# Last group of a chunked state-space layer: the order of the output parts around the last tanh and the last chunk

**Profile.** How to read it: one execution, slowest core, us unless ns; L and a number is a source line. 1 busy time by engine, 2 the same in 40 slices (tenths; PEclk the granted TensorE clock), 3 DMA queues, 4 the chain that set the end, 5 groups by cost and what they waited for, 6 DMA issues and landing times.

```text
span 2190.9 us, 27655 instructions
## 1 busy us (share of the span) xinstructions
PE 2144.7 (98%) x9998; PEld 1699.1 (78%) x9998; DVE 1282.7 (59%) x2112; ACT 780.2 (36%) x1023; POOL 88.9 (4%) x130
## 2 busy tenths in 40 slices
PE   7999999999999999999999999989999999999999
PEld 5887877778787778777788888768877778776787
DVE  5567767677777767678752323262237777566333
ACT  5232424323242423334441212352234446554211
POOL 0000000000000000000000000000000001100000
PEclk9999999999999999999999999999999999999999
DMA  6555556555555655555463423433332322012332
GB/s 214 168 152 164 175 153 177 151 146 168 167 164 158 177 151 164 159 156 181 157 226 106 154 96 132 143 103 105 96 88 67 101 75 87 34 58 67 126 115 96
DMA packets 213856, 294.44 MB, mean 134 GB/s; under 512 B 16074, under 2 KB 150114, under 8 KB 212642
## 3 DMA queue, kind: packets, MB, share of 16 engines
q1 hardware_dynamic: 200722, 256.12, 38.1%
q0 software_dynamic: 8624, 29.04, 4.8%
q10 hardware_dynamic: 4448, 8.45, 1.1%
HBM read 273.51 MB, written 20.05 MB: 134 GB/s over the span
## 4 chain that ended last, share of the span: by engine, by line
PE 95%; DVE 2%; ACT 1%; DMA 1%; issue 1%; ACTq 0%; POOL 0%; DVEq 0%; SPq 0%; POOLq 0%
PE ps L2220 28%; PE ps L2221 28%; PE ps L2222 28%; PE ps L2308 2%; PE ps L2312 1%; PE ps L2549 1%; PE ps L2547 1%; PE ps L2569 1%; PE ps L2460 1%; PE ps L2290 1%; PE ps L2550 1%; PE ps L2560 0%; PE ps L2385 0%; PE ps L2292 0%; DMA vrows<-in_kv_a_norm_dram 0%
## 5 line engine op out<-in xcount | busy, mean ns | idle before, releaser
L2220 PE MATMUL ps<-hn_hi,w_hi 128*128 128x512 f32 x1280 | 517.8, 405 | 0.1
L2221 PE MATMUL ps<-hn_lo,w_hi 128*128 128x512 f32 x1280 | 505.6, 395 | 0.0
L2222 PE MATMUL ps<-hn_hi,w_lo 128*128 128x512 f32 x1280 | 505.5, 395 | 0.0
L1658 DVE TENSOR_TENSOR w_lo<-w_raw,w_hi 128x1024 fp32r<-128x1024 f32 x174 | 213.4, 1229 | 426.6 <-ACT w_hi L1047 425.1
L1047 ACT ACTIVATE w_hi<-w_raw 128x1024 fp32r<-128x1024 f32 x174 | 183.8, 1060 | 486.7 <-PE ps L2222 446.3
L1407 DVE TENSOR_TENSOR w_lo<-w_raw,w_hi 128x1024 fp32r<-128x1024 f32 x162 | 198.2, 1224 | 227.7 <-ACT w_hi L920 227.2
L920 ACT ACTIVATE w_hi<-w_raw 128x1024 fp32r<-128x1024 f32 x162 | 171.3, 1058 | 432.3 <-PE ps L2222 413.4
L2220 PEld LDWEIGHTS ps<-hn_hi,w_hi 128*128 128x128 f32 x1280 | 240.1, 188 | 62.6 <-DVE w_lo L1407 3.4
L2221 PEld LDWEIGHTS ps<-hn_lo,w_hi 128*128 128x128 f32 x1280 | 240.2, 188 | 60.7 <-issue 5.0
L2222 PEld LDWEIGHTS ps<-hn_hi,w_lo 128*128 128x128 f32 x1280 | 239.9, 187 | 58.8
L2220 PE MATMUL ps<-w_hi,y_hi 128*128 128x512 f32 x512 | 205.7, 402 | 7.5 <-DVE y_lo L1667 7.5
(11 more groups left out here) (366 smaller groups left out, 2690.3 us busy)
## 6 DMA issues: line engine op xcount, KB each, us to landing
ada_raw<-in_w_ada_dram SPq DMA_DIRECT2D x128, 384.0 KB, 3.4
w_raw<-in_ssm_w_in_dram SPq DMA_DIRECT2D x96, 512.0 KB, 4.6
w_raw<-in_ssm_w_in_dram SPq DMA_DIRECT2D x128, 256.0 KB, 4.2
w_raw<-in_w_in_dram SPq DMA_DIRECT2D x64, 512.0 KB, 3.9
w_raw<-in_ssm_w_out_dram SPq DMA_DIRECT2D x60, 512.0 KB, 3.9
csb<-cs_rows POOLq DMA_DIRECT2D x32, 512.0 KB, 6.8
w_raw<-in_w_out_dram SPq DMA_DIRECT2D x32, 512.0 KB, 3.9
y_rows<-yt POOLq DMA_DIRECT2D x8, 1024.0 KB, 4.7
```

What stands on the lines that cost most here:

```text
L1658: nc.vector.tensor_tensor(w_lo[:, slot, :], w_raw[:, slot, :], w_hi[:, slot, :].bitcast(F32), ALU.subtract).then_inc(lo_ready, 1)
L2220: nc.tensor.matmul(out_, a_hi, b_hi, start=start, stop=False)
L2221: nc.tensor.matmul(out_, a_hi, b_lo, start=False, stop=False)
L2222: return nc.tensor.matmul(out_, a_lo, b_hi, start=False, stop=stop)
```

**Timings so far.**

- median of three runs: 2194.42 us (2192.72 to 2194.52)
- the profiled execution's own time: 2192.71 us
- its span in the profile: 2190.9 us
- TensorE busy: 2144.7 us, 98% of the span
- VectorE busy: 1282.7 us, 59%
- ScalarE busy: 780.2 us, 36%
- TensorE waiting for the low parts of y: 7.5 us in 2 waits, the longest 4.2 us
- granted TensorE clock, 1010 to 1020 us: 1.00 of full speed

**Computes.**

```python
proj = h @ w_in                               # z, x, B, C, dt
z = proj[..., :D_INNER]
xbc = silu(causal_depthwise_conv(xbc, conv_w, conv_b))
y = ssd_chunked_scan(xs * dt[..., None], dt * a, bm, cm)
y = y + d_skip.reshape(g, r, 1) * xs
y = y.reshape(bsz, length, D_INNER) * silu(z)
y = rmsnorm(y, norm_g)
x = x + y @ w_out                             # 512 x 4096 times 4096 x 2048, float32
# then the second block: adaptive norm, w_in, recurrent and attention branches, w_out
```

**Change tried.** Three things. The parts of y's first two blocks (unit 0) are made ahead of the last tanh of z and its product on ScalarE and VectorE; the release of the output banks moves ahead with them and waits for one fewer z product. LAST_SCAN gets a ninth step, 13, behind the sum of the last chunk (step 12): ScalarE and VectorE make the parts of unit 8 there, ahead of the last chunk's collection (step 14). And two buffers of the memory map change places, so that the parts of unit 8 fall on the tanh's buffer and on others that are no longer read by then, in place of the decayed C and the triangular mask.

```diff
-LAST_SCAN = (1, 2, 4, 5, 7, 8, 10, 11)
+LAST_SCAN = (1, 2, 4, 5, 7, 8, 10, 11, 13)
...
-        tri = sb("tri", [P, P], F32, scope1)
         halves = sb("halves", [2, P], F32, scope1)
...
-        prep = sb("prep", [P, 3 * NT, HEADS], F32, scope1)
         silu_c = sb("silu_c", [P, KB], F32, scope1)
         th_c = sb("th_c", [P, KB], F32, scope1)
+        tri = sb("tri", [P, P], F32, scope1)
+        prep = sb("prep", [P, 3 * NT, HEADS], F32, scope1)
...
+        csb = sb("csb", [P, 2, HPG, Q], F32, scope_g)
         th = sb("th", [P, 2, 2, SEQ], F32, scope_g)
-        csb = sb("csb", [P, 2, HPG, Q], F32, scope_g)
...
# ScalarE
                     if prev and u == 0:
+                        if not cur:
+                            y_hi(0)
                         z_tanh(gp, 1)
...
                     if not cur and u in LAST_SCAN:
                         j = LAST_SCAN.index(u)
-                        y_hi(j)
+                        if j:
+                            y_hi(j)
                         out1_hi(0, j + AHEAD)
...
             act.wait_ge(yt_ready, GROUPS * NQ)
-            for j in range(Y_HALF // 2, Y_HALF):
+            for j in range(len(LAST_SCAN), Y_HALF):
...
# VectorE
                     if prev and u == 0:
+                        if not cur:
+                            dve.wait_ge(z_acc_freed, 2 * GROUPS - 1)
+                            dve.sem_inc(d_bank_freed, NT)
+                            y_lo(0)
                         z_silu(gp, 1)
-                        if not cur:
-                            dve.wait_ge(z_acc_freed, 2 * GROUPS)
-                            dve.sem_inc(d_bank_freed, NT)
...
                     if not cur and u in LAST_SCAN:
-                        y_lo(LAST_SCAN.index(u))
+                        if LAST_SCAN.index(u):
+                            y_lo(LAST_SCAN.index(u))
                         out1_lo(0, LAST_SCAN.index(u) + AHEAD)
...
-            for j in range(Y_HALF // 2, Y_HALF):
+            for j in range(len(LAST_SCAN), Y_HALF):
...
# TensorE
-            for u in range(Y_HALF // TKT, OUT1_UPP):
+            for u in range(len(LAST_SCAN), OUT1_UPP):
```

**Outcome.** Change in run time: -0.46%.

The changed kernel takes 2183.29 us (median of five runs, 2181.32 to 2185.05), the kernel before on the same chips 2193.34 us (five runs, 2192.14 to 2194.52). The ratio is 0.9954, 95% interval 0.9941 to 0.9967: about 10 us gained. The profiled execution took 2182.19 us, with a span of 2180.5 us, 10.4 less than before.

What follows compares the result with a forecast made beforehand. The prediction took TensorE, busy for 98% of the span, to bound the kernel. Its terms, 1.6 + 4.15 - 0.9 + 3.0 + 0.5 = 8.3 us gained, gave 2186.2 us, range 2183.6 to 2189.0.

Steps and rivals of the forecast that it cites:

- The first stop: At the projection's end, ahead of unit 0: y's low parts ready at about 1027.5 us, which gives 1.6 us.
- The first stop's clock: Behind the first stop: granted clock 0.64 over 4.8 us cost about 1.7 us; 0.5 of it counted as gained.
- The second stop: Behind the last chunk's sum, ahead of unit 8: TensorE's idle 4.15 us goes, and 3.0 us of clock come back.
- the loss: At units 9 and 10, whose parts come behind the square on ScalarE: 0.9 us allowed for what comes back.
- The shift of the later stages: Behind the two stops: the later stages shift with TensorE, with no size of its own.
- The way to the other side: Before the last skip: VectorE's extra work delays unit 9 by the saving, clock falls; about 2196.5 us; slower: chance 0.02.

**Why the prediction was wrong in its size.**

**The main cause.** TensorE stood idle twice for the low parts of y: where the projection ends, ahead of output unit 0, and behind the last chunk's sum, ahead of unit 8. Behind each stop it ran on a lowered clock. Putting the parts ahead of work that TensorE does not need took 3.32 us out of the first place and 6.22 us out of the second, 9.54 us of a span that shrank by 10.4. When nothing was moved and TensorE was merely kept busy with unread products during the stops, 1.54 and 2.70 us came back. So 4.2 of the 9.5 us were clock; the other 5.3 us were idle time, 6.0 us less 0.7 that came back behind the second stop.

**The first stop: nearly right in its idle time.** The forecast had the low parts ready at 1027.5 us and 1.6 us gained. They ended at 1027.45, and TensorE started 1.75 us earlier (1027.51 against 1029.26).

**The first stop's clock: the term that was mis-sized.** The forecast counted 0.5 of the 1.7 us at which it had priced the lowered clock there, since the stop was only halved. All of it came back: behind the 1.55 us of idle time that were left the granted clock was 1.00, where it had been 0.64 behind 3.32 us. With this part of the change alone the stretch from the projection's end to the first chunk's sum shrank by the same 3.32 us. The clock's share of it, 1.54 us by the kernel with the stops filled, is 1.0 us more than was counted. A partly shortened stop need not keep part of its clock cost.

**The second stop: right in its mechanism, and in its sum by luck.** The forecast had the stop of 4.15 us gone, with 3.0 us of clock back and 0.9 us lost in the next two units. The sum, 6.25 us, stands beside 6.22 measured, and 6.21 in the kernel with the ninth unit added and the first stop left as it was. But the clock gave 2.70 us, 0.3 less than it was priced at, and the loss was 0.7 us, 0.2 less; with unit 8 starting 4.2 us earlier behind the sum, the errors cancel. The loss has the cause that was forecast. The low parts of units 9 and 10 came behind the square and let these units start 0.33 and 0.18 us late, and behind each such wait the second product started 0.34 us after the first in place of 0.23.

**The shift of the later stages: not quite rigid.** The forecast let everything behind move with TensorE. It moved by 9.5 us up to the column sums of the squares and by 10.4 at the end. The difference of 0.9 us is the balance of granted clocks at untouched places, told below. One profile of each kernel does not show that it belongs to the change, and the runs of a kernel spread by more than it does (2181.32 to 2185.05).

**The sum.** 8.3 us were forecast, and 10.05 measured between the medians. The range ended at 2183.6 and the median lies at 2183.29. The mis-sized clock term makes 1.0 us of the difference, the most of any term; the other terms, partly against each other, make 0.2, and the rest is inside what the runs spread. A further 1.1 us lies in the start: the forecast counted down from 2194.42 us, the median of three runs of the kernel before, and five runs gave 2193.34.

**The way to the other side** in the forecast was that VectorE's extra work ahead of the last skip would make unit 9 wait for as long as was saved, at a lowered clock. That work, 2.6 us, fitted into the 2.54 us in which VectorE had been waiting, to within an overlap of 0.1: the skip starts 0.02 us behind the sum, as before, and the clock stayed at 1.00.

**What to carry to other kernels.**

A stop of the engine that sets the time is priced as its idle time plus the slow stretch behind it: here 3.3 us of idle time dragged 1.5 us behind it, and 4.2 us dragged 2.7. Read the granted clock behind each stop before sizing what its removal is worth, and when a stop is only shortened, let the range reach from none of the slow stretch to the whole of it. Where engines that feed it wait for the same event as it does, look at what they could make while they wait, and whether buffers that have been read for the last time can hold it.

**What the runs showed of the hardware.**

The fall of the clock is to one level. Behind the stops the products of 512 columns start 0.43 us apart, elsewhere 0.23 us: the clock at 1.2 and at 2.4 GHz. Two products behind the first stop of the kernel before:

```profile
1030.15 0.63 PE L2220 MATMUL ps<-w_hi,y_hi 128*128 128x512 f32 x1
1030.58 0.63 PE L2221 MATMUL ps<-w_lo,y_hi 128*128 128x512 f32 x1
```

The Trainium skill, "TensorE: Matmul & The Clock Gate", section "Back-to-back issue gap", gives the columns divided by 1.2 GHz for the low level, an estimate of 427 ns for 512 columns. By that rule the trace agrees. For an isolated product at 2.4 GHz that section of the Trainium skill has a formula by which 512 columns take an estimated 216 ns. In this kernel's stream, with a weight load for each product, the spacing is 0.233 us, and the measurement decides.

The slow stretch need not begin with the first product behind a stop. In the kernel before TensorE starts again at 1029.26 us, and its products become slow at about 1029.9; in the kernel with the ninth unit added and this stop left as it was, behind the same 3.32 us of idle time, it starts at 1029.42, and they become slow at about 1031.0. The stretch from the projection's end to the first chunk's sum is 17.00 us in both.

At the two places of the change, the clock fell behind every stop of 3.32 to 4.16 us in which TensorE was left idle, and held behind both of 1.55 us. In between, the length of a stop alone does not settle it. Later in the kernel TensorE waits for VectorE ahead of the recurrent branch's gates, 2.15 us in the kernel before and 2.15 us in the kernel after. In the timeline of the kernel before:

```profile
1739.09 3.00 PE L2460 MATMUL ps<-lt,wblk 128*128 128x512 f32 x4 [2.15 <-DVE lt L1912]
```

and in that of the kernel after:

```profile
1730.28 1.98 PE L2465 MATMUL ps<-lt,wblk 128*128 128x512 f32 x4 [2.15 <-DVE lt L1917]
```

The same four products take 3.00 and 1.98 us. The windows of 30 us around them, first of the kernel before:

```profile
1725.00:1755.00 30.00, 27.85 (x117) 21.09 (x115) 23.21 (x31) 14.44 (x18) 2.08 (x4) 0.94 0.42 124
```

and of the kernel after:

```profile
1715.00:1745.00 30.00, 27.85 (x125) 21.58 (x124) 24.13 (x32) 16.05 (x18) 2.08 (x4) 1.00 0.43 125
```

A fall of the clock cost 0.06 of 30 us, an estimated 1.8 us, in one and nothing in the other. In the kernels of the experiments the stop is 2.15 or 2.16 us long, and the clock over the like 30 us was 0.94 in all three. Elsewhere it went the other way: around 32 single-column products within the second output panel, where TensorE does not stop, the clock over 20 us was 0.91 before and 0.83 after. And behind the end of the output projection it was 0.77 over 30 us before and 0.89 after. These three places make up the last 0.9 us: the kernel after is ahead by 9.51 us at the column sums, by 7.9 behind the single-column products, by 8.81 at the stop ahead of the gates, and by 10.4 from there to the end. Such falls come and go at places whose work has not changed; what decides them was not tried, and they blur a comparison of single runs by one to two us.
